# Attention value products over each head's own 64 columns instead of its pair's 128

### What is the reference?

```python
HEAD_DIM = 64
...
    e = jnp.exp(s - m)
    denom = jnp.sum(e, axis=-1, keepdims=True)
    if sink is not None:
        denom = denom + jnp.exp(sinkb - m)
    o = jnp.einsum('bhgnqk,bhnkd->bhgnqd', e, vw.astype(jnp.float32)) / denom
...
    p = jax.nn.softmax(logits, axis=-1).astype(v.dtype)
    p_loc = p[..., :n_loc].reshape(B, H, GRID_W, kh, NA_KW)
    return jnp.einsum('bhcij,bhicjd->bhcd', p_loc, vw) + jnp.einsum('bhcn,bhnd->bhcd', p[..., n_loc:], v_ctx)
```

### Which lines change?

Each value product's moving operand becomes the 64 columns of its head (of its key head in A) instead of 128. The four heads of a PSUM bank lie side by side in its first 256 columns, and one VectorE operation takes them out where B, M and N had two.

```diff
-def pair_of(h):
-    return slice(128 * (h // 2), 128 * (h // 2) + 128)
...
-                m = t.matmul(u.ps[:, (h % 4) * P:(h % 4 + 1) * P], K.probsT[:, i, j * P:(j + 1) * P], val(h, j), start=(j == 0), stop=(j == nj - 1))
+                m = t.matmul(u.ps[:, (h % 4) * HD:(h % 4 + 1) * HD], K.probsT[:, i, j * P:(j + 1) * P], val(h, j), start=(j == 0), stop=(j == nj - 1))
...
-                 lambda qt: S, lambda h, j: K.va[:, j, :], [K.taken_out(("qb.1", 3)), K.taken_out(("vb", 1))])
+                 lambda qt: S, lambda h, j: K.va[:, j, hp(h // 4)], [K.taken_out(("qb.1", 3)), K.taken_out(("vb", 1))])
...
-                 lambda qt: S, lambda h, j: K.vb[:, j, pair_of(h)], [],
+                 lambda qt: S, lambda h, j: K.vb[:, j, hp(h)], [],
...
-                 lambda qt: 256 if qt < 2 else 512, lambda h, j: K.v_tm[:, j, pair_of(h)],
+                 lambda qt: 256 if qt < 2 else 512, lambda h, j: K.v_tm[:, j, hp(h)],
...
-                 lambda qt: 512, lambda h, j: K.nv[:, j, pair_of(h)], [K.taken_out(("nv", 3))])
+                 lambda qt: 512, lambda h, j: K.nv[:, j, hp(h)], [K.taken_out(("nv", 3))])
...
-            if same_half:
-                v.tensor_tensor(d.rearrange("p (h d) -> p h d", h=4), u.ps.rearrange("p (h x) -> p h x", h=4)[:, :, 64 * hg:64 * hg + 64],
-                                bc(r, 64), ALU.mult).then_inc(K.empty[u.b], 1)
-            else:
-                d = d.rearrange("p (c e d) -> p c e d", c=2, e=2)
-                po, r_ = u.ps.rearrange("p (c e x) -> p c e x", c=2, e=2), r.rearrange("p (c e) -> p c e", c=2)
-                v.tensor_tensor(d[:, :, 0], po[:, :, 0, 0:64], bc(r_[:, :, 0], 64), ALU.mult)
-                v.tensor_tensor(d[:, :, 1], po[:, :, 1, 64:128], bc(r_[:, :, 1], 64), ALU.mult).then_inc(K.empty[u.b], 1)
+            v.tensor_tensor(d.rearrange("p (h d) -> p h d", h=4), u.ps[:, 0:256].rearrange("p (h d) -> p h d", h=4), bc(r, HD), ALU.mult).then_inc(K.empty[u.b], 1)
```

More of the change, by code:

```diff
@@ L1441, in ve_mods, with ve_attention @@
     v.tensor_copy(K.modrow[:, :], u.ps[0:2, :]).then_inc(K.empty[u.b], 1)
-def ve_attention(K, name, items, nk, dst, same_half=False, bias=None, part=0, sink=None, during=None):
+def ve_attention(K, name, items, nk, dst, bias=None, part=0, sink=None, during=None):
     v, N, base, c = K.v, len(items), K.note[name], K.v_count
@@ L1568, in ve_first_mix @@
     v.wait_ge(K.sem("small_in"), 16)
-    ve_attention(K, "A", items, lambda qt: S, lambda qt: K.o_tm[:, qt, 0:512], same_half=True, bias=t5, sink=lambda h: K.small_rows[:, h:h + 1])
+    ve_attention(K, "A", items, lambda qt: S, lambda qt: K.o_tm[:, qt, 0:512], bias=t5, sink=lambda h: K.small_rows[:, h:h + 1])
     ve_attention(K, "B", items, lambda qt: S, lambda qt: K.o_tm[:, qt, 512:1024], bias=lambda h, qt: t5(h + 8, qt),
```

### Where does the old version spend its time?

The page is one execution under the profiler, slowest core; times in us unless marked ns, Lnnn a source line. Parts: engine busy times, 40 slices in busy tenths (PEclk is TensorE's granted clock), DMA queues, the critical chain, the costliest instruction groups (busy, mean ns, idle before and its releaser), DMA issues.

```text
span 1288.5 us, 13534 instructions
## 1 busy us (share of the span) xinstructions
PE 1114.3 (86%) x5466; PEld 837.5 (65%) x5466; DVE 561.4 (44%) x855; ACT 434.5 (34%) x695; POOL 187.9 (15%) x207
## 2 busy tenths in 40 slices
PE   4989998999996978977899977699596998998987
PEld 3866566989983614743688734487175767786765
DVE  3654444544445424113645725633243333554543
ACT  4333433444443413222542122223113426212342
POOL 1600103000001212021000000022023000740001
PEclk9985998999999887989899877799888798998988
DMA  7750145565555362203202240023414042122030
GB/s 258 245 174 1 37 142 181 183 194 195 173 189 186 108 231 61 91 13 98 66 1 66 66 131 1 1 66 98 163 34 133 17 120 68 37 74 96 1 131 33
DMA packets 82626, 134.02 MB, mean 104 GB/s; under 512 B 3761, under 2 KB 41475, under 8 KB 82308
## 3 DMA queue, kind: packets, MB, share of 16 engines
q1 hardware_dynamic: 79520, 120.54, 28.8%
q0 software_dynamic: 2032, 8.08, 1.8%
q10 hardware_dynamic: 1012, 4.53, 1.0%
HBM read 132.04 MB, written 1.10 MB: 103 GB/s over the span
## 4 chain that ended last, share of the span: by engine, by line
PE 78%; DVE 7%; ACT 6%; DMA 4%; issue 3%; POOL 1%; ACTq 0%; DVEq 0%; POOLq 0%
PE banks L475 35%; PE banks L593 10%; PE banks L679 7%; PE banks L698 7%; PE banks L544 5%; PE banks L567 5%; PE banks L585 4%; DMA wraw<-in_l_w_mod 3%; PE banks L574 3%; ACT w_hi L975 2%; DVE w_lo L1380 2%; PE banks L518 1%; ACT uT_hi L1012 1%; ACT probs L993 1%; PE banks L623 1%
## 5 line engine op out<-in xcount | busy, mean ns | idle before, releaser
L1380 DVE TENSOR_TENSOR w_lo<-wraw,w_hi 128x2048 fp32r<-128x2048 f32 (+2 forms) x74 | 174.5, 2360 | 256.1 <-ACT w_hi L975 256.0
L975 ACT CAST w_hi<-wraw 128x2048 fp32r<-128x2048 f32 (+2 forms) x74 | 137.5, 1860 | 257.3 <-PE banks L475 217.6
L475 PE MATMUL banks<-w_hi,uT_hi 128*128 128x512 f32 (+2 forms) x464 | 182.3, 393 | 3.4 <-DVE uT_lo L1393 3.2
L475 PE MATMUL banks<-w_lo,uT_hi 128*128 128x512 f32 (+2 forms) x464 | 181.0, 390 | 0.0
L475 PE MATMUL banks<-w_hi,uT_lo 128*128 128x512 f32 (+2 forms) x464 | 180.5, 389 | 0.0
L544 PE MATMUL banks<-wraw,csilu 128*2 128x512 f32 x168 | 85.0, 659 | 33.6 <-DMA wraw<-in_l_w_mod 31.9
L475 PE MATMUL banks<-uT_hi,w_hi 128*128 128x256 f32 (+1 forms) x264 | 94.0, 356 | 16.5 <-DVE w_lo L1380 9.4
L475 PEld LDWEIGHTS banks<-w_hi,uT_hi 128*128 128x128 f32 x464 | 90.6, 195 | 22.5 <-issue 5.7
L475 PEld LDWEIGHTS banks<-w_hi,uT_lo 128*128 128x128 f32 x464 | 90.3, 195 | 16.7
L475 PEld LDWEIGHTS banks<-w_lo,uT_hi 128*128 128x128 f32 x464 | 90.4, 195 | 16.2
L475 PE MATMUL banks<-uT_lo,w_hi 128*128 128x256 f32 (+1 forms) x264 | 91.4, 346 | 0.0
(11 more groups left out here) (242 smaller groups left out, 1835.9 us busy)
## 6 DMA issues: line engine op xcount, KB each, us to landing
wraw<-in_l_w_in SPq DMA_DIRECT2D x26, 1024.0 KB, 5.2
wraw<-in_l_w_mod SPq DMA_DIRECT2D x21, 1024.0 KB, 5.2
wraw<-in_w_up SPq DMA_DIRECT2D x12, 1024.0 KB, 5.5
wraw<-in_w_down SPq DMA_DIRECT2D x10, 1024.0 KB, 5.1
wraw<-in_l_w_out SPq DMA_DIRECT2D x8, 1024.0 KB, 5.1
wraw<-in_w_in SPq DMA_DIRECT2D x6, 1024.0 KB, 6.2
H<-in_w_down SPq DMA_DIRECT2D x6, 1024.0 KB, 5.0
H<-in_w_up SPq DMA_DIRECT2D x4, 1024.0 KB, 5.4
```

The lines of the kernel that those rows point to most:

```text
L475: m = t.matmul(u.ps[:, 0:n], l[x], r[y], start=(kc + k + j == 0), stop=(kc == kparts - 1 and k == kn - 1 and j == 2))
L975: a.copy(K.halves(name)[0], K.raw(name)).then_inc(K.sem("weights_hi"), 1)
L1380: v.tensor_tensor(lo, K.raw(name), hi.bitcast(F32), ALU.subtract).then_inc(K.sem("weights_lo"), 1)
```

### How long did it take before?

| | |
|---|---|
| time, median of 3 runs | 1289.69 us (1288.67 to 1289.71) |
| profiled execution | 1289.78 us, span 1288.5 us |
| mean granted TensorE clock | 0.904 |
| PE busy | 1114.3 us (86%) |
| PEld busy | 837.5 us (65%) |
| DVE busy | 561.4 us (44%) |
| ACT busy | 434.5 us (34%) |
| chain that ended last, PE's share | 78% |
| L585 matmuls, 448 | 69.3 us busy, 297 ns mean |
| L585 weight loads, 448 | 63.4 us busy, 214 ns mean |

### What was predicted before the run?

TensorE was taken to bound the attentions. With a saving of 6 us, losses of 19 in B and 28 in N, and M as before, 1289.7 - 6 + 19 + 28 = 1330 us, range 1283 to 1374.

### Faster or slower?

The edit cost 3.1% of the run time.

The changed kernel took 1327.16 us (median of 4; before 1289.36), a ratio of 1.0306 with a 95% interval of [1.0281, 1.0330]. A ratio leaves out executions more than 1.5% above the fastest of their kernel, which here are two of the ten in the last experiment. The profiled execution of the changed kernel is the longest of its four, 1331.05 us, so the losses read from it are some 3 us larger than those of the medians. In the profiled executions TensorE's mean granted clock fell from 0.904 to 0.868.

The account below looks back on a forecast made before the run.

Parts of the forecast that it names:

- The clock does not rise: In A's tail and N's first items, thinner value products may leave TensorE at 0.50; chance of a slower kernel 0.70.
- 19 us forecast: Attention B runs at A's pitch, 2.62 us an item instead of 1.44: 16 x 1.18 = 19 us lost.
- 28 us forecast: Attention N stays at 0.50; its items have twice the keys, so an estimated 12 x 2.36 = 28 us lost.
- M: right: Attention M begins low but likely rises as before on scores and transposes; if it fails, a further 45 us.
- The saving of 6 us: Value products in the attentions fall to 0.10 us: 0.012 us on 384 instructions, 0.02 on A's 64, some 6 us.

Follow-up runs that it names:

- the last experiment: The changed kernel with 128 columns in A's last 4 items, all of B and N's first 4; 1284.94 us, 0.9987 of the kernel before.

### Why the forecast of a loss was right, and which term of it was not

The change halves the columns that the value products of the four attentions A, B, M and N stream (128 before: wide; 64 now: thin), and that leaves TensorE at 1.2 GHz in two of them, B and N, that used to run mostly at 2.4 GHz. In the profiled executions attention B went from 23.5 to 39.4 us and N from 41.1 to 65.9: 15.9 + 24.8 = 40.7 of the 41.2 us between the spans. The forecast was 1330 us by this mechanism; the kernel took 1327.2, before 1289.4.

**The clock does not rise: right.** The argument was that A runs at a granted clock of 0.50 (1.2 GHz) although TensorE is never idle in it, that the rise came in A's tail, its last items, where no scores are left, and that the change thins that tail's products. With every product at 128 columns again, and the merged VectorE operation of the change kept, the time was 1.0008 [0.9993, 1.0023] of the kernel before. With A's products alone thin it was 1.0114, with N's alone thin 1.0183, together 2.97% of the 3.06%. The width of the products is the cause; the merged operation costs nothing. Thin products do not always hold the clock down, though: in M and in N's own tail it rose on thin products too, so why A's tail and N's first items fail is not shown beyond their width.

The Trainium skill ("TensorE: Matmul & The Clock Gate", Part 1) says that the throttled clock is the default and that sustained matmul activity releases it. A's tail, with its rise under full-width products, agrees. N stayed at 0.50 for most of 65.9 us although the profile shows TensorE busy throughout; there the measurement decides.

**B: right in direction, 19 us forecast, 15.9 measured.** The time from one item of B (128 queries of one head) to the next, its pitch, was taken to become A's old 2.62 us. A thin product at half clock takes 0.75 us per four instructions where a wide one takes 0.85, so the pitch became 2.52, for 1.44 before. The forecast also multiplied the difference by all 16 items, though B has a pause, in which TensorE waits for ScalarE and VectorE, that took 2.15 us of the chain of waits at either clock. Behind B another 2.6 us went on 16 modulation products, and 2.2 us came back on the way to M; the forecast had neither.

**B can lose its clock by itself: not foreseen.** The forecast had B at risk only through what A hands on. With B and M thin alone, B began at 1.00, fell to 0.50 at its pause, and took 32.2 us for 23.5; the kernel took 1298.1 us for 1287.9, all four executions 1294.8 or more. The kernel before has the same pause and kept 1.00; so did the traced execution of a run with B wide and most other products thin. What else decides the fall is open: of that last run three executions in ten were some 15 us longer, and of a run with B thin and A's and N's critical items wide four in ten lost nothing.

**N: 28 us forecast, 24.8 measured.** Twelve items were taken to lose twice B's excess per item, 2.36 us each. The chain gives a pitch of 4.65 us now and 2.53 before, an excess of 2.12.

**M: right.** It begins at 0.50 as well, but rises before and after the change, and took 53.9 and 53.8 us.

**The saving of 6 us: wrong, nearly nothing.** This is the term that failed: a gain of 0.012 us on each of 384 instructions at the full clock and of 0.02 on the 64 of A. It rested on a product of 4 columns elsewhere in the kernel that seemed to need 0.098 us per weight load, (715.82 - 713.48) / 24. The 24 is a miscount: it is the 9 loads of one listing and the 15 of the next, but the second begins before the first ends, at 714.37, and runs on beyond 715.82. The trace has 20 loads from 713.48 up to the one at 715.82, or 0.117 us each. The second listing shows the pace (start us, us, engine, operation):

```profile
714.37 1.76 PEld L593 LDWEIGHTS banks<-glog,sq 128*128 128x128 f32 x15
```

One of these loads takes 0.19 us and the next starts before it ends: (1.76 - 0.19) / 14 = 0.112 us from load to load, the pace that value products of 128 columns had already. In M at 1.00 they kept it. Timeline rows of one M item, before and after:

```profile
642.78 0.97 PEld L585 LDWEIGHTS banks<-arena,probsT 128*128 128x128 f32 x8
643.67 0.30 PEld L567 LDWEIGHTS banks<-arena 96*128 96x128 f32 x2
```

```profile
657.38 0.97 PEld L581 LDWEIGHTS banks<-arena,probsT 128*128 128x128 f32 x8
658.27 0.30 PEld L563 LDWEIGHTS banks<-arena 96*128 96x128 f32 x2
```

Eight loads take 0.89 us, 0.111 each, with 128 columns behind each of them or with 64. The chain put 0.05 us less on the value products and 0.05 more on the scores after them; the item kept 2.2 us. Where thin products ran in B or N at the full clock, in other runs, an item did get 0.05 us shorter (1.39 us for 1.44 in B, 2.48 for 2.53 in N), under 1 us in 16 items; in the changed kernel both were at half clock. In A, 13 items do save 0.10 us each, 1.3 in all, but behind them the clock has not risen: the last 12 value instructions take 2.45 us for 1.86 and B's first scores 1.16 for 0.64, which gives 1.1 back. A took 39.3 us before and 39.1 after.

That 1330 came so near is partly luck: the loss was overestimated (47 us for 40.7 in the profiled executions) by as much as the saving.

### What carries over to other kernels?

Before thinning a matmul, look in the trace for where TensorE's granted clock rises and what ran just before, and count whatever follows at half clock into the price; the busy share does not tell, as A and N were busy throughout at 0.50. Compare the pace of the weight loads too: here loads of 128x128 already set it, and halving the moving columns saved at most 0.05 us an item at the full clock. Full-width products in a few places (the last items of one attention, the first of another, and all of the one with a pause) kept seven of ten executions at the old mean clock (0.902 to 0.907), and brought no measurable gain: 0.9987 [0.9958, 1.0015] of the kernel before. Listings of neighbouring windows can show the same instruction twice, so a pace is read from one listing.

### What did the runs show of the hardware that was not expected?

- At a granted 1.00, thin products kept the clock in M and in N's later items, where TensorE never waits, but in a traced execution lost it in B, at a pause of 2.2 us in which TensorE was busy for 0.86 us; wide ones kept it there through 2.7 us with 1.36 busy. The idle time is 1.34 us in both.
- Float32 weight loads of 128x128 came 0.111 us apart between value products at the full clock whatever their width (0.112 between products of 4 columns), and about 0.20 us apart at half clock (1.60 us for 8 in N). The Trainium skill ("TensorE: Matmul & The Clock Gate", LDWEIGHTS) gives a load a time that goes by its columns alone, 107 ns for 128 by an estimate from its formula; the first number agrees, the second is nearly twice it, and the measurement decides.
